# Sums of squares of a state-space norm: two rounded products with ones in place of one full-precision product

### What does this kernel compute?

```python
u = (y.reshape(b, L, D_INNER) * jax.nn.silu(z.astype(f32))).reshape(b, L, N_SSM_GROUPS, D_INNER // N_SSM_GROUPS)
u = u * lax.rsqrt(jnp.mean(u * u, axis=-1, keepdims=True) + EPS)
u = u.reshape(b, L, D_INNER) * ssm_norm.astype(f32)
```

### Which lines change?

The sum of squares is split: ScalarE copies it, rounded, to the high half (over the second square, which is no longer needed), VectorE subtracts that from the sum to get the low half (over the sum), and TensorE multiplies both halves by a rounded matrix of ones, adding them up in the same accumulator. The copy and the subtraction are placed at block UN[g] + 2. TensorE waits for the subtraction instead of the sum. The rounded ones are written once, at block 130.

```diff
+        u_sq_r = at("u_sq_r", [P, 4, T], f32r, R0 + (KT + 4) * TB)
+        ones_r = at("ones_r", [P, P], f32r, R0 + (KT + 8) * TB)
...
             def softmax(b):
 
+                if b == SEL:
+                    act.wait_ge(consts_made, 4)
+                    func(ones_r[:, :], ones[:, :])
...
                             func(u_sq[:, 2 * (g % 2) + n, :], u[:, 2 * g + n, :], ACT.Square).then_inc(un_sq, 1)
+                    if d == 2:
+                        act.wait_ge(un_add, g + 1)
+                        func(u_sq_r[:, 2 * (g % 2) + 1, :], u_sq[:, 2 * (g % 2), :]).then_inc(un_hi, 1)
...
                         v.tensor_tensor(two[:, 0], two[:, 0], two[:, 1], ALU.add).then_inc(un_add, 1)
+                    if b == UN[g] + 2:
+                        total, high = u_sq[:, 2 * (g % 2), :], u_sq_r[:, 2 * (g % 2) + 1, :]
+                        dve.wait_ge(un_hi, g + 1)
+                        v.tensor_tensor(u_sq_r[:, 2 * (g % 2), :], total, high.bitcast(fp32), ALU.subtract)\
+                            .then_inc(un_lo, 1)
...
-                        pe.wait_ge(un_add, g + 1)
-                        mm(u_psum(g), ones[:, :], u_sq[:, 2 * (g % 2), :], start=True, stop=True).then_inc(un_mm, 1)
+                        pe.wait_ge(un_lo, g + 1)
+                        mm(u_psum(g), ones_r[:, :], u_sq_r[:, 2 * (g % 2) + 1, :], start=True, stop=False)
+                        mm(u_psum(g), ones_r[:, :], u_sq_r[:, 2 * (g % 2), :], start=False, stop=True).then_inc(un_mm, 1)
```

More of the change, by code:

```diff
@@ L350, in bass_hybrid_decoder_layer @@
             "bcs_cp bc_cp bc_out sx_mul bp_done bd_cp s2_dec s2_sum st_sum st_mul z_tanh u_done qb_in k_mul k_red sm_pe max_dve "
-            "p_sub p_exp p_sum p_done v_mm vm_done vs_mm v_cp smp_cp own_done us_done un_sq un_add un_mm un_sd un_mul u_hi u_lo "
+            "p_sub p_exp p_sum p_done v_mm vm_done vs_mm v_cp smp_cp own_done us_done un_sq un_add un_hi un_lo un_mm un_sd un_mul u_hi u_lo "
             "a_hi_done a_lo_done ao_sum ao_hi ao_lo tk_acc tk_sum tk_tr ts_dve ts_pe ts_act tk_cp0 tk_cp1 tk_sd m_x1 x1_back x1_out x1_in r2_sd "
@@ L360, in bass_hybrid_decoder_layer @@
          u_done, qb_in, k_mul, k_red, sm_pe, max_dve, p_sub, p_exp, p_sum, p_done, v_mm, vm_done,
-         vs_mm, v_cp, smp_cp, own_done, us_done, un_sq, un_add, un_mm, un_sd, un_mul, u_hi, u_lo, a_hi_done, a_lo_done, ao_sum, ao_hi, ao_lo, tk_acc, tk_sum,
+         vs_mm, v_cp, smp_cp, own_done, us_done, un_sq, un_add, un_hi, un_lo, un_mm, un_sd, un_mul, u_hi, u_lo, a_hi_done, a_lo_done, ao_sum, ao_hi, ao_lo, tk_acc, tk_sum,
          tk_tr, ts_dve, ts_pe, ts_act, tk_cp0, tk_cp1, tk_sd, m_x1, x1_back, x1_out, x1_in, r2_sd, r2_diag, r2_mm, ff_tanh, ff_prod, ff_hi,
```

### What does the profiler show before the change?

One profiled execution on the slowest core, in us unless ns is written; L12 is line 12 of the kernel. 1 busy time (PEld: TensorE's weight loads), 2 busy tenths in 40 slices (PEclk: granted clock), 3 DMA queues, 4 the chain that ended last, 5 costly groups with the idle time before them and its releaser, 6 DMA issues.

```text
span 1770.3 us, 35343 instructions
## 1 busy us (share of the span) xinstructions
PE 1751.1 (99%) x14494; PEld 1709.1 (97%) x14494; DVE 1153.0 (65%) x1679; ACT 910.9 (51%) x1716; POOL 288.0 (16%) x319
## 2 busy tenths in 40 slices
PE   8999999999999999999999999999999999999997
PEld 8999999999999999889999999999999999999997
DVE  6467788899987657745745766666666666444443
ACT  5544566555676556633454645555455454434342
POOL 2166876786000000000000000000000000000000
PEclk8999999999999999999999999999999999999999
DMA  8589988899789998785665486776777776655552
GB/s 248 176 269 323 319 283 272 284 295 288 237 258 347 312 329 313 265 300 181 187 219 185 132 284 221 226 233 216 240 218 230 230 228 191 216 178 191 172 180 91
DMA packets 395202, 423.50 MB, mean 239 GB/s; under 512 B 13040, under 2 KB 371888, under 8 KB 394000
## 3 DMA queue, kind: packets, MB, share of 16 engines
q10 hardware_dynamic: 284480, 285.62, 50.5%
q1 hardware_dynamic: 110208, 134.95, 22.9%
q0 software_dynamic: 352, 0.67, 0.2%
HBM read 402.79 MB, written 18.66 MB: 238 GB/s over the span
## 4 chain that ended last, share of the span: by engine, by line
PE 97%; DVE 1%; ACT 1%; DMA 1%; issue 0%; DVEq 0%; SPq 0%; ACTq 0%
PE gemm L1788 30%; PE gemm L1789 30%; PE gemm L1790 30%; PE side L2042 2%; PE side L1750 1%; DMA xtok<-in_x_prompt 1%; PE side L1940 0%; DVE w_lo L1218 0%; DVE y L1210 0%; PE side L1956 0%; ACT w_hi L792 0%; PE side L1990 0%; PE side L2063 0%; DVE x_lo L1210 0%; PE side L1997 0%; PE side L1996 0%
## 5 line engine op out<-in xcount | busy, mean ns | idle before, releaser
L1218 DVE TENSOR_TENSOR w_lo<-raw,w_hi 128x1024 fp32r<-128x1024 f32 (+1 forms) x562 | 698.2, 1245 | 569.5 <-ACT w_hi L792 568.6
L1788 PE MATMUL gemm<-x_hi,w_hi 128*128 128x264 f32 x3312 | 949.8, 287 | 0.3 <-DVE w_lo L1218 0.2
L1790 PE MATMUL gemm<-x_hi,w_lo 128*128 128x264 f32 x3312 | 939.6, 284 | 0.0
L1789 PE MATMUL gemm<-x_lo,w_hi 128*128 128x264 f32 x3312 | 939.5, 284 | 0.0
L792 ACT ACTIVATE w_hi<-raw 128x1024 fp32r<-128x1024 f32 (+1 forms) x562 | 585.6, 1045 | 656.7 <-PE gemm L1790 656.4
L1788 PEld LDWEIGHTS gemm<-x_hi,w_hi 128*128 128x128 f32 x3312 | 625.1, 189 | 13.7 <-issue 11.9
L1789 PEld LDWEIGHTS gemm<-x_lo,w_hi 128*128 128x128 f32 x3312 | 625.7, 189 | 0.7 <-issue 0.5
L1790 PEld LDWEIGHTS gemm<-x_hi,w_lo 128*128 128x128 f32 x3312 | 622.1, 188 | 0.0
L760 POOL TENSOR_TENSOR kv<-kv,qb 128x256 f32<-128x256 f32 x256 | 248.0, 1003 | 107.8 <-DMA kv<-in_cache_k 107.8
L1789 PE MATMUL gemm<-g_lo,w_hi 128*128 128x264 f32 x704 | 200.6, 285 | 0.0
L1788 PE MATMUL gemm<-g_hi,w_hi 128*128 128x264 f32 x704 | 200.2, 284 | 0.0
(11 more groups left out here) (338 smaller groups left out, 1388.3 us busy)
## 6 DMA issues: line engine op xcount, KB each, us to landing
raw<-in_w_in ACTq DMA_DIRECT2D x99, 1024.0 KB, 7.3
raw<-in_w_gate ACTq DMA_DIRECT2D x44, 1024.0 KB, 5.4
raw<-in_w_up ACTq DMA_DIRECT2D x44, 1024.0 KB, 5.3
raw<-in_w_down ACTq DMA_DIRECT2D x40, 1024.0 KB, 5.6
kv<-in_cache_k SPq DMA_DIRECT2D x64, 512.0 KB, 6.1
kv<-in_cache_v SPq DMA_DIRECT2D x44, 512.0 KB, 6.9
st<-in_state_ssm SPq DMA_DIRECT2D x64, 256.0 KB, 5.6
raw<-in_w_ssm_out ACTq DMA_DIRECT2D x16, 1024.0 KB, 6.8
```

Of the source, the lines that this page charges most:

```text
L1218: v.tensor_tensor(w_lo[:, s, 0:blk.kts, cols], raw[:, s, 0:blk.kts, cols], w_hi[:, b % RING, 0:blk.kts].bitcast(fp32), ALU.subtract).then_ ...
L1788: mm(out, w_hi[:, b % RING, k], pr.hi[:, x], start=(x == 0), stop=False)
L1789: mm(out, w_hi[:, b % RING, k], pr.lo[:, x], start=False, stop=False)
L1790: ins = mm(out, w_lo[:, s, k, cols], pr.hi[:, x], start=False, stop=(x == pr.kt - 1))
```

### How long did it take before?

| what | value |
|---|---|
| time, median of 3 runs | 1771.92 us (1771.91 to 1771.92) |
| span of the profiled execution | 1770.3 us |
| TensorE busy | 1751.1 us, 99% |
| VectorE busy | 1153.0 us, 65% |
| ScalarE busy | 910.9 us, 51% |
| TensorE's share of the chain that ended last | 97% |

### What was expected?

It took TensorE to bound the 40 us of the change; the seventh product's 4.1 us delay, less two last savings of 0.2 us each, left a 3.7 us loss: 1775.5 us, range 1772.6 to 1777.2.

### Did it help?

New time over old: 1.0029, so close to no change.

The changed kernel takes 1776.06 us (median of 13 runs, 1773.12 to 1777.89) against 1771.68 us before (13 runs, 1769.52 to 1772.29): a ratio of 1.0029, 95% interval 1.0022 to 1.0036, or 4.4 us by the medians.

What follows compares the result with a forecast made beforehand.

Steps and rivals of the forecast that it cites:

- Two rounded products take 0.25 us of TensorE where one full-precision product takes 0.45, 1.7 us in all: Products with ones, eight groups: two rounded ones replace each full-precision one, removing about 0.2 us eight times, 1.7 us in all.
- The fifth product is held up by 1.2 us, the seventh starts 4.1 us later: TensorE's products with ones for groups five and seven: waiting for late subtractions on VectorE costs 1.2 us and some 4.1 us.
- 3.7 us remain: Net loss of the kernel: the seventh product's 4.1 us delay, less the last two savings of 0.2 us each.
- Later waits have room: After the seventh product: no further loss, as VectorE is by then less late than TensorE; no size given.
- If every subtraction is done in time, only the saving is left, 1770.2 us: Not-slower case: TensorE's place in the program lies further behind VectorE's than read, so no subtraction is late; time 1770.2 us.
- Neither is costly by itself: Added copy on ScalarE and subtraction on VectorE, per group some 0.42 us each: claimed not costly by themselves.

### Why was the prediction right?

The main cause: VectorE works in the order of the program, and the subtraction that TensorE now waits for was put behind a reciprocal (1.80 us) and two scalings (0.90 us together) of another group. In the seventh group's block the trace has the reciprocal at 713.83 us, the scalings at 715.66 and the subtraction at 716.48. TensorE stood idle for 5.0 us before three of the eight products, 3.3 us of it before the seventh. With nothing changed but the order, the subtraction ahead of the reciprocal in the same block, the kernel took 1771.5 us instead of 1776.1. The stretch around the change, from one value product at about 645 us to another at about 807, then took 162.2 us instead of 166.5 (161.3 before the change). With the wait kept and the old full-precision product put back, the kernel took 1777.8 us.

That VectorE's queue is strictly first in, first out is stated by the Trainium skill, page "TensorE: Matmul & The Clock Gate", section "Architectural detail: the array is 16× 32×32, not 1× 128×128"; the run with the changed order agrees: its seventh subtraction starts at 712.21 us, 0.34 us ahead of the reciprocal.

Point by point:

- *Two rounded products take 0.25 us of TensorE where one full-precision product takes 0.45, 1.7 us in all.* Right: for the first and the third group, where nothing waited and the stream of weight products ran on, the two start 0.12 us apart and the next product 0.12 us after them. With the subtraction on GpSimd none of the eight waited, and from the start of the first to that of the eighth it took 34.82 us instead of 36.35, 0.22 us less for each. With the full-precision product behind the same wait the stretch was 1.1 us longer (167.6 against 166.5), while its waits were 0.4 us shorter. The Trainium skill, page "FP8 and Floating Point Precision", section "TensorE Precision Notes", gives a true fp32 product four passes through the array; the trace comes near it, with 0.45 us against 0.12, less than four times as long.
- *The fifth product is held up by 1.2 us, the seventh starts 4.1 us later.* Right: they started 1.3 and 4.4 us later. The lateness of the fifth holds two waits, 1.08 us of its own and 0.62 before the fourth, which the prediction does not name, less the savings up to there. The subtraction of the seventh group began at 716.48 us; 716.5 was forecast for its end. The step that carried this was to follow the squares of the eighth group back to the sixth product: in the trace VectorE stands idle for 2.66 us in that loop, until ScalarE has made the high half of the weights that comes behind the squares, and then takes up the low half, the reciprocal and the scalings ahead of the subtraction.
- *3.7 us remain.* Too small as a sum: it is 5.2 us in the stretch of the profiled execution and 4.4 by the medians. (Added to the 1771.9 us before, 3.7 would also give 1775.6 and not 1775.5.) The missing term is the clock: after the wait of 3.3 us TensorE was granted half its clock from 718.4 to 722 us, which cost about 1.6 us, 17 products taking 3.6 us instead of 2.0. The Trainium skill, page "TensorE: Matmul & The Clock Gate", section "What's actually happening", knows two states, 1.2 and 2.4 GHz, set by how busy the array has been; the trace shows these two, a granted clock of 0.50 from 719 to 721 us and 1.00 around it. With 24 products of no use put into that wait the clock stayed at 1.00; the stretch was 1.6 us shorter, 164.8 us, and the kernel took 1775.0 us. With this term the sum is 5.3 us. So the waits were foreseen and one cost behind them was not, and that the time came within 0.6 us of the forecast is in part luck: the medians differ by 0.8 us less than the stretches, for a reason that stays open.
- *Later waits have room.* Right for the changed kernel: behind the eighth product TensorE waited for nothing up to 742 us.
- *If every subtraction is done in time, only the saving is left, 1770.2 us.* This step fails: done in time, the subtraction still costs VectorE time. With sum, copy and subtraction moved ahead of the reciprocals one block earlier, the wait for the subtraction fell from 5.0 to 0.8 us and the kernel still took 1771.4 us, with a stretch of 163.4 us against 161.3 before. VectorE is busy for 26.9 of the 27 us from 712 to 739 us already before the change; eight more instructions of 0.43 us, and its waits for the copies, show up in the low halves that it makes afterwards, for which TensorE waited 2.3 us. With the subtraction on GpSimd, which does nothing else there, the stretch fell to 160.6 us: 0.6 us under the kernel before, of the 1.7 forecast, with 0.8 us of waits for low halves left. "Neither is costly by itself" was wrong for VectorE.

### What carries over to other kernels?

Ask of a new operation not only how long it takes but what stands before it in its engine's queue at that block, and what the engine that waits for it does meanwhile; here 0.43 us of subtraction made 5.0 us of waiting, and order alone took it down to 2.0. An engine that shows 65% over the whole span can be full where it counts, so read its busy time in the stretch of the change before calling added work free. A saving of 1.7 us on the busiest engine is not worth a hand-over to a full one: give the work to an engine that is idle there. Even so the gain here was 0.6 us of the stretch, and the times alone don't show it.

### What did the runs show of the hardware?

The price of TensorE's idle time can fall due later: after 3.3 us of waiting it worked 1.4 us at the full clock and then 3.6 us at half, 1.6 us on top of the wait. With a full-precision product behind a wait of 3.29 us the half clock was there at once, from 717 to 720 us; why the moment differs is not shown. The waits of 0.62 and 1.08 us in the changed kernel left the clock at 1.00. With 24 products of no use in the gap it stayed at 1.00 too.

GpSimd made the subtraction of 128 by 264 elements in 0.76 us, VectorE in 0.43; a reciprocal of the same shape took VectorE 1.80 us. A full-precision product of 128 by 128 with 264 columns held TensorE for 0.45 us, a rounded one for 0.12.
